# A two-direction RWKV scan: from one unrolled TensorE program over four units to two loops over rounds

**Profile.** How to read it: one execution, slowest core, us unless ns; L and a number is a source line. 1 busy time by engine, 2 the same in 40 slices (tenths; PEclk the granted TensorE clock), 3 DMA queues, 4 the chain that set the end, 5 groups by cost and what they waited for, 6 DMA issues and landing times. The chain is left out here.

```text
span 3274.1 us, 64217 instructions
## 1 busy us (share of the span) xinstructions
PE 3035.5 (93%) x25576; PEld 2480.9 (76%) x25576; DVE 2352.6 (72%) x3467; ACT 1769.2 (54%) x2875; POOL 573.8 (18%) x620
## 2 busy tenths in 40 slices
PE   5998889999797898879999999997999999999998
PEld 4775568878673777769987888856788888888887
DVE  5868754468847334577857777654899999999998
ACT  2524343232314554345436443764788888888887
POOL 0007124321101233138323111430000000000000
PEclk8998999999898999989989998998999999999999
DMA  6535224446211000158732887402999999999997
GB/s 227 170 104 19 103 90 149 142 150 204 97 58 26 4 5 4 36 187 275 272 107 78 295 311 292 124 27 79 334 371 367 373 367 367 370 363 374 368 359 262
DMA packets 337363, 647.53 MB, mean 198 GB/s; under 512 B 23853, under 2 KB 144281, under 8 KB 337113
## 3 DMA queue, kind: packets, MB, share of 16 engines
q1 hardware_dynamic: 316233, 568.38, 51.1%
q0 software_dynamic: 20160, 73.41, 6.2%
q10 hardware_dynamic: 720, 2.23, 0.2%
HBM read 641.34 MB, written 1.05 MB: 196 GB/s over the span
## 5 line engine op out<-in xcount | busy, mean ns | idle before, releaser
L5011 DVE TENSOR_TENSOR weights_lo<-raw_ring,weights_hi 128x1024 fp32r<-128x1024 f32 x336 | 400.9, 1220 | 36.8 <-ACT weights_hi L4941 29.4
L4941 ACT ACTIVATE weights_hi<-raw_ring 128x1024 fp32r<-128x1024 f32 x336 | 356.8, 1065 | 91.0 <-PE bank_pair L4877 54.7
L4877 PE MATMUL bank_pair<-weights_hi,expert_x_hi 128*128 128x512 f32 x896 | 282.4, 396 | 4.9 <-DVE weights_lo L5011 4.8
L5011 DVE TENSOR_TENSOR weights_lo<-H,weights_hi 128x1024 fp32r<-128x1024 f32 x224 | 268.7, 1221 | 24.7 <-ACT weights_hi L4941 17.4
L4877 PE MATMUL bank_pair<-weights_hi,expert_x_lo 128*128 128x512 f32 x896 | 277.7, 391 | 0.0
L4877 PE MATMUL bank_pair<-weights_lo,expert_x_hi 128*128 128x512 f32 x896 | 277.3, 391 | 0.0
L4941 ACT ACTIVATE weights_hi<-H 128x1024 fp32r<-128x1024 f32 x224 | 236.5, 1060 | 58.1 <-PE bank_pair L4877 43.2
L2707 DVE SCALAR_TENSOR_TENSOR conv<-bank_pair,vec,conv 128x189 f32<-128x189 f32 (+3 forms) x396 | 138.5, 428 | 147.1 <-ACT conv L2667 147.1
L4877 PEld LDWEIGHTS bank_pair<-weights_hi,expert_x_lo 128*128 128x128 f32 x896 | 168.9, 188 | 36.2
L4877 PEld LDWEIGHTS bank_pair<-weights_lo,expert_x_hi 128*128 128x128 f32 x896 | 168.7, 188 | 36.2
L4877 PEld LDWEIGHTS bank_pair<-weights_hi,expert_x_hi 128*128 128x128 f32 x896 | 164.1, 189 | 36.4 <-issue 5.1
(11 more groups left out here) (805 smaller groups left out, 8128.5 us busy)
## 6 DMA issues: line engine op xcount, KB each, us to landing
raw_ring<-in_moe_w_gate SPq DMA_DIRECT2D x64, 1024.0 KB, 6.3
raw_ring<-in_moe_w_up SPq DMA_DIRECT2D x56, 1024.0 KB, 7.0
ring_up<-in_ffn_w_up SPq DMA_DIRECT2D x110, 512.0 KB, 4.1
H<-in_moe_w_down SPq DMA_DIRECT2D x48, 1024.0 KB, 5.2
raw_ring<-in_moe_w_down SPq DMA_DIRECT2D x48, 1024.0 KB, 5.2
mod_ring_ada<-in_w_ada POOLq DMA_DIRECT2D x84, 512.0 KB, 6.4
ring_down<-in_ffn_w_down SPq DMA_DIRECT2D x66, 512.0 KB, 5.9
H<-in_moe_w_gate SPq DMA_DIRECT2D x32, 1024.0 KB, 7.2
```

What stands on the lines that cost most here:

```text
L4877: ins = nc.tensor.matmul(bank, x[:, k * SEATS:(k + 1) * SEATS].bitcast(F32R), w[:, j * WIDE:(j + 1) * WIDE], start=k == 0 and i == 0, stop ...
L4941: nc.scalar.activation(hi[:, u % CUTS].bitcast(F32R), raw_part(u), ACT.Copy).then_inc(cut.sem, 1)
L5011: nc.vector.tensor_tensor(lo[:, u % CUTS].bitcast(F32R), raw_part(u), hi[:, u % CUTS], ALU.subtract).then_inc(parted.sem, 1)
```

**Starting point.**

- Time, median of 3 (lowest to highest): 3270.95 us (3264.14 to 3374.4)
- Profiled execution, its own time: 3275.88 us
- Its span: 3274.1 us
- PE busy over the span: 3035.5 us (93%)
- DVE / ACT / POOL busy: 2352.6 / 1769.2 / 573.8 us
- Scan, read as the window 1062 to 1375 us: 313 us

**Task.**

```python
def rwkv7_scan(r, w, k, v, kk, a, S):
    # S_t = S_{t-1} (diag(w_t) - kk_t^T (a_t * kk_t)) + v_t^T k_t ;  y_t = S_t r_t
    def step(S, inp):
        rt, wt, kt, vt, kkt, at = inp
        sa = jnp.einsum("bhvk,bhk->bhv", S, -kkt)
        S = S * wt[:, :, None, :] + sa[..., None] * (kkt * at)[:, :, None, :] + vt[..., None] * kt[:, :, None, :]
        return S, jnp.einsum("bhvk,bhk->bhv", S, rt)
```

**Patch.** The scan is now made of 16 rounds; a round handles one half of the heads (m % 2) in both directions, called lanes, and rounds alternate between the halves. TensorE's program is the round -1, a loop over the 8 rounds without reads (`Fori`), a loop over the rounds with reads except the last, and the last two. Its tiles have the same address in every round, and a wait inside the loops compares a semaphore of its own with the loop's register, followed by a `sem_inc`. What earlier was one tile per unit is copied in and out for that: GpSimd copies the state and the values to fixed tiles. V is turned by whole 128x128 transposes in each round, where before it was turned by 64-column pieces in half of the turns and kept. The joint products of beta and kappa with alpha and rho become separate ones. The other engines' programs stay unrolled. The front steps (CT, CC, LK) of the following round lie beside level 6 of a round, and U, S and O fall into the following round. The semaphores of four earlier stages are given free by `retire`. Below, the old order and the old bodies of the steps are left out, as are the other engines' bodies.

```diff
+RW_ROUNDS = 4 * RW_TURNS
+RW_READS = 2 * RW_TURNS
+LANES = (0, 1)
+def rwkv_order(engine, n):
+    late, read, more = n >= 1, n >= RW_READS, n + 1 < RW_ROUNDS
+    inside = 0 <= n < RW_ROUNDS
+    def lane(d, *steps):
+        at = {"'": n - 1, "+": n + 1}
+        return [(d, s.rstrip("'+"), at.get(s[-1], n)) for s in steps]
+    def both(*steps):
+        return [x for d in LANES for x in lane(d, *steps)]
+    fore = [lane(d, "CT+", "CC+", "LK+") if more else [] for d in LANES]
+    reads, behind, kept = ["RKB"] * read, ["O'"] if n > RW_READS else [], ["S'"] if more else []
+    if engine == "pe":
+        if n < 0:
+            return fore[0] + fore[1]
+        if read:
+            behind = ["O'"]
+        if not inside:
+            return both("U'", *behind)
+        return [*both("Y2", "D1", *["R"] * read, "U'"), *both("E2", *kept, *behind), *both("Y3", "D2"), *both("V", "KB"), *both("E3", "LKV"), *both("Y4", "D3", *reads), *both("E4"),
+                *both("Y5", "D4"), *both("E5"), *lane(0, "Y6", "D5"), *fore[0], *lane(1, "Y6", "D5"), *fore[1], *both("E6")]
+    if engine == "act":
+        scales = both("shrink+", "grow+") if more else []
+        if n < 0:
+            return scales
+        behind = ["U'"]
+        if not inside:
+            return both(*behind)
+        return [*both("Y2", "D1", *behind), *scales, *both("Y3", "D2"), *both("KB"), *both("Y4", "D3"), *both("Y5", "D4"), *both("Y6", "D5")]
+    if engine == "dve":
+        last = lane(0, "last+") + lane(1, "last+") if more else []
+        if n < 0:
+            return fore[0] + fore[1] + last
+        if not inside:
+            return both(*behind)
+        return [*both("copy"), *both("E2", *kept, *behind), *both("E3", "LKV"), *both(*reads), *both("E4"), *both("E5"), *fore[0], *fore[1], *both("E6"), *last]
+    if n == RW_ROUNDS:
+        return []
+    ahead = [*both("ident+"), *both("alpha+"), *(both("scale'") if late and more else []), *both("state+", "vn+"), *both("beta+", "kappa+")] if more else []
+    return [*ahead, *(both("rho+") if more and n + 1 >= RW_READS else []), *both(*["R"] * (read and inside))]
...
+class ScanSignals:
+    LAG = {"U": 1, "S": 1, "O": 1, "E6": 1, "kappa": -1}
+    STEPS = {"act": ("D1", "D2", "D3", "D4", "D5", "U", "KB", "grow", "shrink"),
+             "dve": ("CC", "LK", "E2", "E3", "E4", "E5", "E6", "S", "O", "LKV", "RKB", "last", "copy"),
+             "pool": ("alpha", "kappa", "rho", "scale", "R")}
     def __init__(self, core):
-        self.sems, self.at_step = {}, {}
-        for u, unit in enumerate(RW_UNITS):
-            for e in ("pe", "act", "dve", "pool"):
-                self.sems[e, unit] = core.counter(f"rw_{e}_step{u}")
-                steps = [(it, "exp" if step[:3] == "exp" else step) for it, step in rwkv_steps(e) if step[:3] != "exp" or int(step[3]) == u % 2]
-                steps = ([(-1, "exp")] if e == "act" else [(-1, "S")] if e == "dve" else []) + steps
-                for i, which in enumerate(steps):
-                    self.at_step[e, unit, which] = i + 1
-                self.at_step[e, unit, "all"] = len(steps)
-    def wait(self, eng, e, unit, it, step):
-        s = self.sems[e, unit]
-        eng.wait_ge(s.sem, s.at(self.at_step[e, unit, (it, step)]))
-    def done(self, ins, e, unit):
-        ins.then_inc(self.sems[e, unit].sem, 1)
+        self.sems = {(e, lane, s): core.counter(f"rw_{e}_{s}_{lane}") for e, steps in self.STEPS.items() for lane in LANES for s in steps}
+        self.level = max(c.base for c in self.sems.values()) + 1
+        self.pe = [core.counter(f"rw_pe_steps_{lane}") for lane in LANES]
+        self.pe_at, self.pe_n = {}, 0
+        for n in range(-1, RW_ROUNDS + 1):
+            for d, step, m in rwkv_order("pe", n):
+                if d == 0:
+                    self.pe_n += 1
+                    self.pe_at[step, m] = self.pe_n
+    def value(self, step, m):
+        return self.level + m + 1 + self.LAG.get(step, 0)
+    def first(self, step):
+        return RW_READS if step in ("R", "RKB", "rho", "O") else -1 if step in ("U", "S") else 0
+    def align(self, eng):
+        for (e, lane, s), c in self.sems.items():
+            by = self.value(s, self.first(s) - 1) - c.base
+            if by:
+                eng.sem_inc(c.sem, by)
...
+    core.retire("first_mod_tile", "even_", "in_tile", "in_bank")
...
+        names = ("shrink", "kappa", "alpha", "rho", "e1", "e", "y", "d", "lk", "w", "vn", "store0", "store1")
+        T = [{n: tile(f"{n}_{d}") for n in names} for d in LANES]
...
+        Y = [slot(levels[d], 0)[:, :, :, 0:C // 2] for d in LANES]
+        E = [slot(levels[d], 0)[:, :, :, C // 2:C] for d in LANES]
+        TURN = [slot(levels[d], 1) for d in LANES]
+        SLOT0, SLOT1, SLOT2 = ([slot(front[d], i) for d in LANES] for i in range(3))
+        WIDE = [front[d][:, :, 4 * C:8 * C].rearrange("p r (j two t) -> p r j two t", j=2, two=2) for d in LANES]
...
             def turn(out, x):
                 for j in (0, 1):
-                    pair = slice(2 * j, 2 * j + 2)
-                    ins = nc.tensor.transpose(out[:, pair].rearrange("p n t -> p (n t)"), x[:, pair].rearrange("p n t -> p (n t)"), st.C("ident"))
+                    ins = nc.tensor.transpose(out[:, j].rearrange("p r t -> p (r t)"), x[:, 2 * j:2 * j + 2].rearrange("p n t -> p (n t)"), st.C("ident"))
...
-            for it, step, units in rwkv_order("pe"):
-                latent, fresh = rwkv_kinds(it)
-                for unit in units:
...
+            def rounds_from(n, at):
+                def wait(e, lane, step):
+                    pe.wait_ge(sig.sems[e, lane, step].sem, at)
+                    if not isinstance(at, int):
+                        pe.sem_inc(carried.sem, 1)
+                        carried.n += times
+                for d, step, m in rwkv_order("pe", n):
+                    t = T[d]
+                    kind, l = step.rstrip("123456"), int(step[-1]) if step[-1].isdigit() else 0
                     if step == "CT":
+                        wait("pool", d, "kappa")
+                        if n >= 0:
+                            wait("dve", d, "RKB" if n >= RW_READS else "LKV")
+                        ins = cross(SLOT0[d], [(t["beta"], t["alpha"])])
+                    elif step == "CC":
+                        ins = cross_both(WIDE[d], t["alpha"], t["sources"])
+                    elif step == "LK":
+                        ins = cross(SLOT1[d], [(t["kappa"], t["alpha"])])
+                    elif kind == "Y":
+                        if l == 2:
+                            wait("dve", d, "E6")
+                            wait("dve", d, "CC")
                         else:
+                            wait("dve", d, f"E{l - 1}")
+                        e = t["e1" if l == 2 else "e"]
+                        ins = cross_late(Y[d], l, lambda rows, k: t["c"][rows, k], lambda rows, k: half_columns(e[rows, k], l, 1 - d))
+                    elif kind == "D":
+                        ins = turn(TURN[d], t["e1" if l == 1 else "e"])
+                    elif kind == "E":
+                        wait("act", d, f"D{l - 1}")
+                        ins = cross_late(E[d], l, lambda rows, k: t["d"][rows, k], lambda rows, k: packed(t["y"][rows, k, 0:C // 2], l))
+                    elif step == "R":
+                        wait("dve", d, "LK")
+                        wait("pool", d, "rho")
+                        ins = own(SLOT1[d], t["state"], t["rho"])
+                    elif step == "U":
+                        if n < RW_READS:
+                            wait("dve", d, "LK")
+                        elif n == RW_ROUNDS:
+                            wait("dve", d, "E6")
+                            pe.wait_ge(sig.sems["dve", d, "RKB"].sem, at - 1)
+                        ins = own(SLOT0[d], t["e"], t["w"])
+                    elif step == "S":
+                        wait("act", d, "U")
+                        ins = cross(SLOT0[d], [(t["kappa_t"], t["vt"]), (t["beta_t"], t["u"])])
+                    elif step == "O":
+                        if n + 1 >= RW_ROUNDS:
+                            wait("act", d, "U")
+                        ins = cross(SLOT1[d], [(t["vt"], t["rk"]), (t["u"], t["rb"])])
+                    elif step == "V":
+                        if n + 1 < RW_ROUNDS:
+                            wait("dve", d, "S")
+                        if n >= RW_READS:
+                            wait("dve", d, "O")
+                        ins = turn(SLOT2[d], t["vn"])
                     elif step == "KB":
+                        turn(SLOT0[d], t["kappa"])
+                        ins = turn(SLOT1[d], t["beta"])
                     elif step == "LKV":
+                        wait("act", d, "KB")
+                        ins = own(SLOT0[d], t["lk"], t["vt"])
+                    else:
+                        wait("dve", d, "LKV")
+                        cross(SLOT0[d], [(t["kappa"], t["rho"])])
```

(226 more changed lines are left out.)

210 lines of the change are left out of this document (13 added, 197 removed).

**Forecast.** It took TensorE, busy 90% of the scan, as the bound. Its terms, -20 + 10 + 13 + 16 = +19 us, were cut to about +5 us as partly hidden, giving 3276 us, range 3235 to 3325 us.

**After the run.** New time over old: 1.0101, so slower.

The changed kernel takes 3306.41 us against 3271.3 us (medians; here and in every comparison below, the kernel before ran on the same chip). The ratio is 1.0101, 95% interval 1.0086 to 1.0117: by the medians 35 us slower. From the first memset of the scan stage to the first transfer of the next stage the profiled executions show 1052.9 to 1372.7 us before and 1054.9 to 1417.4 us after, 319.8 against 362.5 us. The stage lost 43 us in this execution, the longest of the changed kernel's seven undisturbed ones (3315.94 us, the others 3294.01 to 3310.28 us); the eighth took 5956.43 us and is left out of the ratio, and without it the median is 3306.01 us.

What follows compares the result with a forecast made beforehand.

Steps and rivals of the forecast that it cites:

- slightly slower: Whole kernel: about 5 us slower, 3276 us, inside the within-2% case, which had chance 0.77.
- gaps inside the levels: Scan, after E4 and E5: TensorE has one lane's products to cover VectorE's write; two 0.4 us gaps a round, 13 us.
- the clock is at 0.99: Scan: TensorE's granted clock, read from the profile before the change; no term of the sum priced a change in it.
- A body that is already there saves 20 us: TensorE's scan loops: fetching fresh instructions was estimated at 30 us; a resident loop body saves perhaps two thirds, 20 us.
- Waits on a register with an increment: TensorE's scan loops: some 36 register-comparing waits a round, each followed by a semaphore increment, cost 1 us a round, 16 us.
- 5% more products: Scan on TensorE: splitting the joint products adds some 5% more matmuls, 500 records, at most 14 us, say 10.
- Part of it hides in PE's queue: Scan on TensorE: part of the summed +19 us is hidden, leaving about +5 us.
- The strongest way to a loss of over 2%: Scan loops: each jump refetches the body, each of 36 waits costs a tenth of 1.1 us; about 3345 us, chance 0.17.

Runs made afterwards that it cites:

- E4: Not a run: a step of the kernel, the E of level 4 in the scan, after which the forecast looked for a gap.
- run 7: Not a run: part of "bodies run 7 and 8 times", which counts the passes through the loop bodies.

**Why the forecast was right in its range and low in its size.**

The forecast was 3276 us, a loss of 5 us, within 2% either way, with 3235 to 3325 us as the range. Measured: 3306.41 us, 35 us slower, inside the range and on the side of "slightly slower". The range held, but not because of the sum: the largest part of the loss is in none of its terms.

- The main cause was not in the sum. At the end of nearly every round TensorE stands for 1.50 us: VectorE works off 1.3 us of front work of the second lane before it writes level 6, and the next round's first product waits for that write. With level 6 put ahead of that front work the kernel took 3278.85 us, 12.6 us over the kernel before instead of 35.1 us. So about two thirds of the loss are this order, the clock behind it included. The forecast looked for gaps inside the levels (after E4 and E5) and asked nowhere which in-order list is longest between the last E of a round and the first Y of the next.
- The clock was taken as given ("the clock is at 0.99"). Behind 8 of the 14 gaps of 1.50 us the granted clock went to its lower level, 1.2 GHz, for about 3 us, and a round without reads then took 20.0 instead of 18.48 us; over the stage it fell from 0.97 to 0.91. With the gap filled by idle products one execution kept 0.97 and a stage of 345.0 us instead of 362.5 us, yet the median of its executions gained nothing, and in two of the four the clock of the whole execution was as low as without the filling (0.955 and 0.956 against 0.951 to 0.958), so the average share of the clock isn't known. The Trainium skill, TensorE: Matmul & The Clock Gate, in its Part 1, says that the gate follows how busy the engine has recently been. These rows agree in part: the falls come behind waits, but six waits of the same 1.50 us have none.
- "A body that is already there saves 20 us": the fetching did stop in steady rounds (one instruction packet in 115 us against 28), but the saving was oversized. It was read from the weight loads' waits on issue, about 30 us; PE itself stood on issue for only 12.3 us in the kernel before and for 7.6 us in the changed one. With the loops written out as plain rounds the changed kernel took 3292.65 us, 26 us over the kernel before instead of 35; the two intervals overlap, so a net price of the loops of 9 us is not clear of noise. What the loops bring is the first pass through each of the two bodies, 5 and 7 us between two rounds in the trace, falls of the clock included, where PE waits up to 2.43 us on issue; this term was missing.
- Waits on a register with an increment, set at 1 us a round: a round of 18.48 us became 17.99 to 18.54 us with the loops written out, so at most 0.5 us, the jump included. Oversized by two or more.
- 5% more products, set at 10 us: 480 more records, 4.8%, so the count was right. Their price belongs to what remains with the late write undone, 12.6 us with loops and 15.4 us without. Steady rounds of 17.81 us without reads and 20.89 us with reads stand against means of 17.2 and 20.2 us in the kernel before, between like copies on ScalarE (1082.25 to 1168.32 and 1244.68 to 1345.72 us, five intervals each). What in this rest is the products' and what the two chains' was not parted.
- The gaps inside the levels, two of 0.4 us a round, 13 us in all: measured 0.26 us for ScalarE in levels 4 and 5 (5.8 us in all) and, in rounds with reads, 0.74 us for VectorE (about 5 us in all). The size is about right, though it was ScalarE's copy that ended most of them. That the lane's chain sets the pace there showed when TensorE's order was put as both lanes' Y and then both lanes' transposes: with fewer array switches the kernel was slower still, 3317.17 us.
- "Part of it hides in PE's queue", which took the sum from 19 to 5 us, had no row behind it, and no run shows anything of it.
- The strongest way to a loss of over 2%, a refetch at each jump, didn't come: the gap at the jump is 1.50 us against 1.26 us without a jump. (Its price per wait was a tenth of 1.1 us, called the longest issue gap; the longest wait on issue in its own rows is 1.5 us.) The Trainium skill, Runtime: NRT & Kernel Launch, under Instruction fetch mechanics, says that a taken branch whose target is outside the current window of two pages stalls for a fetch, and that a page holds 256 instructions. By that each jump back over a round of some 1150 products and weight loads would have stalled; the trace shows stops on the first pass through each body only, and the measurement decides.

**What to carry to other kernels.**

When two lanes share in-order engines and rounds are chained, write down for each engine the list between the last step of a round and the first of the next: work for later that stands ahead of the write on which the next round opens is paid in full each round, and a gap that recurs may lower TensorE's clock as well. Here that order was worth 22 of the 35 us lost. A loop in place of an unrolled stream trades many short stops on issue against longer ones on the first pass; with bodies run 7 and 8 times these about cancelled (3278.85 us with loops, 3279.67 us without, the level-6 write early in both).

**Not expected of the hardware.**

- The granted clock falls behind waits of TensorE as short as 1.50 us, and not behind each: the two waits that end at 1130.79 and 1150.79 us look alike, and only the first is followed by 0.50. With the level-6 write early, where no wait of 1.50 us is left, a fall still came behind a wait of 0.74 us; what starts a fall is not shown. The lines are the wait and the columns of a window 3 us behind it:

```profile
1335.35 0.43 PE L3252 MATMUL bank_pair<-const,cw 64*64 64x32 f32 x16 [0.74 <-DVE const L3480]
1338.00:1341.00 3.00, 3.00 (x82) 2.61 (x76) 0.36 (x2) 0.46 (x2) 0.42 (x1) 0.50 0.00 0
```

- About 36 semaphore increments a round, which in a loop go with steady rounds of 18.48 us, made the same rounds written out 97 us longer in all, with stops of up to 2.6 us on issue and a mean clock of 0.80.
